# Sixteen late weight products placed one per attention unit, 28 converted expert blocks instead of 24, and a router weight table laid out by partition

## The edit

1. The late products stand at key step 10 of every attention unit, one in each of the 16 units. The first two output projection weight loads now wait for late products 14 and 15, and the addresses of the buffers that follow are exchanged accordingly.
2. 28 expert blocks are converted instead of 24: all of expert 13 and the gate block of expert 21 are added. Two of the casts are issued ahead of the first three, six (20 to 23, 26, 27) behind the late loads 2, 4, 6, 8, 10, 12; the four casts that stood behind the second output projection weight load are no longer there.
3. The router weights are laid out by partition on the host, 2304 contiguous bytes for each, where the DMA before gathered 144 bytes at a time.

```diff
--- before.py
+++ after.py
@@ -43,7 +43,7 @@
     return order
 
 
-CAST = (3, 7, 11, 15, 19, 23, 27, 31)
+CAST = [(x, kind) for x in (3, 7, 11, 15, 19, 23, 27, 31, 13) for kind in range(3)] + [(21, 0)]
 SEQ = tile_order()
 SLOT = [x if what == "expert" else 32 + x for what, x in SEQ]
 
@@ -98,7 +98,7 @@
 AHEAD = 3
 ONES_KT = (9, 11, 13, 15, 17)
 DVE_KT = tuple(kt for kt in range(18) if kt not in ONES_KT)
-LATE_AT = {((3 * i // 2) // 2, 7 if (3 * i // 2) % 2 == 0 else 12): i for i in range(16)}
+LATE_AT = {(i, 10): i for i in range(16)}
 
 
 def prepared_after(u, kt):
@@ -165,7 +165,7 @@
     ln1_b = din("ln1_b", [1, D])
     ln2_w = din("ln2_w", [1, D])
     ln2_b = din("ln2_b", [1, D])
-    w_rt = din("w_rt", [D, 36])
+    w_rt = din("w_rt", [128, 16 * 36])
     b_rt = din("b_rt", [1, 36])
     ew = {k: din("ew_" + k, [ROWS, 2048]) for k in KINDS}
     ident_in = din("ident", [128, 128])
@@ -176,7 +176,7 @@
     tabs = din("tabs", [128, NTAB])
     out = nc.dram_tensor("out", [NTOK, D], F32, kind="ExternalOutput")
     h2d = nc.dram_tensor("h2d", [NTOK, D], BF16, kind="Internal")
-    ewc = nc.dram_tensor("ewc", [3 * len(CAST) * 128, 8192], BF16, kind="Internal")
+    ewc = nc.dram_tensor("ewc", [len(CAST) * 128, 8192], BF16, kind="Internal")
     y2d = nc.dram_tensor("y2d", [2 * NTOK, D], F32, kind="Internal")
 
     base = (nc.sbuf_base + 63) // 64 * 64
@@ -302,7 +302,7 @@
     SUMD = [tile("sumd%d" % i, kb_of[n], [512], F32) for i, n in enumerate(("XiF", "XiB"))]
     SHL2 = [tile("shl2_%d" % i, kb_of["SF0"] + 2 * i, [2, 512]) for i in range(2)]
     rec = tile("rec", kb_of["SB0"], [512], F32)
-    wo = [tile("wo%d" % i, 155 - 16 * i, [16, 512]) for i in range(2)]
+    wo = [tile("wo%d" % i, 139 + 16 * i, [16, 512]) for i in range(2)]
     acc = [tile("acc%d" % t, kb, [2048], F32) for t, kb in enumerate((171, 179, 187, 195, 113, 121, 129, 33))]
     xr = [tile("xr%d" % i, 105 + 2 * i, [512], F32) for i in range(2)]
     tmpo = [tile("tmpo%d" % i, 109 + 2 * i, [512], F32) for i in range(2)]
@@ -316,8 +316,8 @@
     shs = tile("shs", kb_of["mtmp0"], [2, 16])
     L1B = tile("L1B", 41, [2048], F32)
     L1W = tile("L1W", 49, [2048], F32)
-    nb = [tile("nb%d" % i, 155 + 4 * i, [2048]) for i in range(3)]
-    sqj = tile("sqj", 167, [2048])
+    nb = [tile("nb%d" % i, 139 + 4 * i, [2048]) for i in range(3)]
+    sqj = tile("sqj", 151, [2048])
     nT = [tile("nT%d" % i, kb_of[n], [16, 128]) for i, n in enumerate(("SF0", "SB0"))]
     BST = tile("bst", kb_of["sbc"] + 2.625, [8, 4, 6], F32)
     LGT = tile("LGT", 203, [8, 36], F32)
@@ -340,7 +340,7 @@
     OVB = tile("OVB", 107, [NOVER, 32], F32)
     BV = tile("BV", kb_of["SF0"], [16, 5, NTILE])
     hoj = tile("hoj", kb_of["XiF"], [2048])
-    ring = [tile("ring%d" % i, kb, [16, 512]) for i, kb in enumerate((73, 89, 139, 155, 41))]
+    ring = [tile("ring%d" % i, kb, [16, 512]) for i, kb in enumerate((73, 89, 155, 139, 41))]
     xg = [tile("xg%d" % i, kb_of[n], [2048]) for i, n in enumerate(("XiF", "MT"))]
     xgT = [tile("xgT%d" % i, kb_of[n], [16, 128]) for i, n in enumerate(("SF0", "SB0"))]
     sgt = [tile("sgt%d" % i, kb, [512], F32) for i, kb in enumerate((137, 203))]
@@ -402,9 +402,11 @@
             e.dma_start(out=row(wvB[1], 8192), in_=laid_out(w_states, 3, 8192)).then_inc(S["d_wv1"], up("d_wv1", "B", by=16))
             def cast(c):
 
-                x, kind = CAST[c // 3], c % 3
+                x, kind = CAST[c]
                 e.dma_start(out=laid_out(ewc, c, 8192), in_=laid_out(ew[KINDS[kind]], x, 8192)).then_inc(S["d_cast"], up("d_cast", "cast", c, by=16))
 
+            cast(24)
+            cast(25)
             for c in range(3):
                 e.wait_ge(S["d_xo1"], at("d_xo1", "xo", 3 + 2 * c))
                 cast(c)
@@ -460,13 +462,12 @@
             e.memset(qrT[64:128, :, :], 0.0).then_inc(S["pool"], up("pool", "qrT0"))
             for i in range(2, 16):
                 load_late(i)
+                if i % 2 == 0 and i < 14:
+                    cast((20, 21, 22, 23, 26, 27)[i // 2 - 1])
             for cb in range(4):
-                e.wait_ge(S["pe"], at("pe", "late", 15 - cb) if cb < 2 else at("pe", "F", cb - 2, 7))
+                e.wait_ge(S["pe"], at("pe", "late", 14 + cb) if cb < 2 else at("pe", "F", cb - 2, 7))
                 s = "d_wo%d" % (cb % 2)
                 e.dma_start(out=row(wo[cb % 2], 8192), in_=laid_out(w_o, cb, 8192)).then_inc(S[s], up(s, "wo", cb, by=16))
-                if cb == 1:
-                    for c in range(20, 24):
-                        cast(c)
 
             last_row, last_token, last_choice = e.to_reg(ROWS // 4 - 1), e.to_reg(NTOK - 1), e.to_reg(2 * NTOK - 1)
 
@@ -476,10 +477,10 @@
                 if u >= 5:
                     n2, k2 = divmod(u - 5, 3)
                     e.wait_ge(S["pe"], at("pe", ("gate", "up", "down")[k2], n2) if k2 < 2 else at("pe", "down", 4 * n2 + 3))
-                if x in CAST:
-                    if x == CAST[0] and kind == 0:
+                if (x, kind) in CAST:
+                    if (x, kind) == CAST[0]:
                         e.wait_ge(S["d_cast"], C.now("d_cast"))
-                    e.dma_start(out=row(ring[r], 8192), in_=laid_out(ewc, 3 * CAST.index(x) + kind, 8192)).then_inc(S[s], up(s, "unit", u, by=16))
+                    e.dma_start(out=row(ring[r], 8192), in_=laid_out(ewc, CAST.index((x, kind)), 8192)).then_inc(S[s], up(s, "unit", u, by=16))
                     return
                 e.dma_start(out=row(ring[r], 8192), in_=laid_out(ew[KINDS[kind]], x, 8192)).then_inc(S[s], up(s, "unit", u, by=16))
 
@@ -585,7 +586,7 @@
             e.dma_start(out=G1[:, :], in_=bass.AP(b_ada, 2 * 2048, [[0, 128], [1, 2048]])).then_inc(S["d_G1"], 16)
             e.dma_start(out=G2[:, :], in_=bass.AP(b_ada, 5 * 2048, [[0, 128], [1, 2048]])).then_inc(S["d_G2"], 16)
             e.wait_ge(S["pe"], at("pe", "Ev", 7, 4))
-            e.dma_start(out=wrf[:, :, :], in_=bass.AP(w_rt, 0, [[36, 128], [128 * 36, 16], [1, 36]])).then_inc(S["d_wr"], 16)
+            e.dma_start(out=row(wrf, 576), in_=laid_out(w_rt, 0, 576)).then_inc(S["d_wr"], 16)
             for n in range(32):
                 cb, t = divmod(n, 8)
                 if n == 0:
@@ -995,9 +996,8 @@
                         e.wait_ge(S["dve"], at("dve", "Ev", h, kt // 4))
                     if kt == 0 and u >= 2:
                         e.wait_ge(S["dve"], at("dve", "mix", u - 2))
-                    for at_kt in (7, 12):
-                        if kt == 0 and (u - 1, at_kt) in LATE_AT:
-                            e.wait_ge(S["dve"], at("dve", "lateD", LATE_AT[(u - 1, at_kt)]))
+                    if kt == 0 and u:
+                        e.wait_ge(S["dve"], at("dve", "lateD", u - 1))
                     e.wait_ge(S["act"], at("act", "exp", u, kt))
                     p = PE_P[(u * 18 + kt) % 8]
                     m = e.matmul(ps[bO][:, :], lhsT=vh[h % 2][:, kt, :], rhs=p[:, :], start=(kt == 0), stop=(kt == 17))
@@ -2220,8 +2220,7 @@
         "w_o": _blocks(f("w_o")[0], [np.arange(cb * 512, (cb + 1) * 512) for cb in range(4)]),
         "ln1_w": f("ln1_w")[0][None], "ln1_b": f("ln1_b")[0][None],
         "ln2_w": f("ln2_w")[0][None], "ln2_b": f("ln2_b")[0][None],
-        "w_rt": np.ascontiguousarray(np.concatenate(
-            [f("router_group_w")[0]] + [f("router_expert_w")[0][g] for g in range(4)], 1)),
+        "w_rt": _blocks(np.concatenate([f("router_group_w")[0]] + [f("router_expert_w")[0][g] for g in range(4)], 1), [np.arange(36)]),
         "b_rt": np.ascontiguousarray(np.concatenate(
             [f("router_group_b")[0].reshape(-1), f("router_expert_b")[0].reshape(-1)])[None]),
         "ew_gate": _by_partition(f("expert_w_gate")[0].reshape(32, D, 512)),
```

## What the kernel has to compute

```python
mod_x = jnp.split(jax.nn.silu(c) @ w_ada + b_ada, 6, axis=-1)
qr, kr, vr, gr, cq, ckv, kpe = split_projection(modulate(x, mod_x[0], mod_x[1]) @ w_in)
...
att = block_attention(q, jnp.concatenate([k_ctx, k_lat], 2), jnp.concatenate([v_ctx, v_lat], 2))
mix = jnp.concatenate([ret, from_heads(att)], -1) @ w_o
h = layer_norm(DEEPNORM_ALPHA * x + mod_x[2][:, None] * mix, ln1_w, ln1_b)
y = moe(modulate(h, mod_x[3], mod_x[4]))
x_out = layer_norm(DEEPNORM_ALPHA * h + mod_x[5][:, None] * y, ln2_w, ln2_b)
# moe: top-1 group of 4, top-2 experts of 8 in it, for each expert
hid = silu(t @ w_gate) * (t @ w_up)      # 2048 -> 512
y += (hid * gate) @ w_down               # 512 -> 2048
```

## Where the time went without the edit

| | us |
|---|---|
| Time, median of 3 runs (2703.47 to 2739.64) | 2707.4 |
| The profiled execution's own time | 2692.13 |
| Span of the profiled execution, core 0 (the slowest) | 2690.6 |
| Spans of all cores | 2603.0 to 2690.6 |
| TensorE busy (share of the span) | 1707.9 (63%) |
| VectorE busy | 1132.2 (42%) |
| ScalarE busy | 758.5 (28%) |
| Chain that ended last: PE / DMA / VectorE | 37% / 32% / 13% |
| `ewc` casts, issue to landing, median by kind | 45.1, 53.6, 48.9 |
| `wrf` from `w_rt` (288 KB), issue to landing | 56.6 |
| Late weight block, issue to landing, median | 16.8 |

### Its profile

One profiled execution on the slowest core, in us unless ns is written; L12 is line 12 of the kernel. 1 busy time (PEld: TensorE's weight loads), 2 busy tenths in 40 slices (PEclk: granted clock), 3 DMA queues, 4 the chain that ended last, 5 costly groups with the idle time before them and its releaser, 6 DMA issues.

```text
span 2690.6 us, 30164 instructions; the slowest of 8 cores (2603.0 to 2690.6 us)
## 1 busy us (share of the span) xinstructions
PE 1707.9 (63%) x9564; PEld 822.6 (31%) x9564; DVE 1132.2 (42%) x2401; ACT 758.5 (28%) x1593; POOL 253.4 (9%) x328
## 2 busy tenths in 40 slices
PE   1259977788868888886426545657474656656620
PEld 1225453344334443432222212323132222222210
DVE  4254424455556777845762212223121312222248
ACT  3313533444445555510342101111011111111113
POOL 0000000000001000000001111112021111111100
PEclk9579989989989999998757778878687878778865
DMA  8994899989898775994658999999999999999975
GB/s 220 178 187 92 154 133 125 135 113 126 119 146 151 126 124 97 132 144 109 120 132 138 229 173 175 215 178 221 184 226 175 233 167 233 176 208 185 205 280 208
DMA packets 60152, 448.76 MB, mean 167 GB/s; under 512 B 22496, under 2 KB 22496, under 8 KB 30304
## 3 DMA queue, kind: packets, MB, share of 16 engines
q0 software_dynamic: 44688, 387.82, 80.9%
q1 hardware_dynamic: 15312, 59.02, 6.5%
HBM read 901.09 MB, written 112.20 MB: 377 GB/s over the span
## 4 chain that ended last, share of the span: by engine, by line
PE 37%; DMA 32%; DVE 13%; issue 6%; another core or an unknown queue 6%; ACT 4%; DVEq 0%; POOL 0%; SPq 0%; ACTq 0%; POOLq 0%
PE ps L651 11%; DMA ring<-ew_gate 10%; DMA ring<-ewc 9%; PE ps L1106 5%; PE ps L1121 4%; PE ps L1100 4%; DMA ring<-ew_down,oix 3%; DMA xr<-x_own 2%; DMA wada<-w_ada 2%; DVE rec L1825 2%; PE ps L985 2%; PE ps L986 2%; PE ps L1003 2%; DMA wkvD<-w_own 2%
## 5 line engine op out<-in xcount | busy, mean ns | idle before, releaser
L1121 PE MATMUL ps<-ring,hidT 128*128 128x512 bf16 x752 | 225.0, 466 | 207.9 <-DMA ring<-ew_down 171.6
L1106 PE MATMUL ps<-ring,xgT 128*128 128x512 bf16 x752 | 226.7, 469 | 176.1 <-DMA ring<-ew_up 139.4
L2052 DVE TENSOR_TENSOR hid<-ps,sgt 128x512 bf16<-128x512 f32 x47 | 32.5, 691 | 634.4 <-PE ps L1106 634.4
L1424 ACT ACTIVATE xgT<-ps,modsT 128x128 bf16<-128x128 bf16 x376 | 136.2, 467 | 413.2 <-PE ps L1091 413.2
L1100 PE MATMUL ps<-ring,xgT 128*128 128x512 bf16 x752 | 193.8, 417 | 77.5 <-DMA ring<-ew_gate 56.7
L2063 DVE SCALAR_TENSOR_TENSOR yt<-ps,gsl,G 128x512 f32<-128x512 f32 x188 | 136.9, 747 | 219.6 <-PE ps L1121 216.2
L1378 ACT ACTIVATE pt<-ps 128x512 bf16<-128x512 f32 x288 | 165.1, 599 | 138.9 <-PE ps L986 115.5
L1432 ACT ACTIVATE sgt<-ps 128x512 f32<-128x512 f32 x47 | 28.1, 597 | 598.6 <-PE ps L1100 598.6
L1121 PEld LDWEIGHTS ps<-ring,hidT 128*128 128x128 bf16 x752 | 82.4, 115 | 335.5 <-issue 294.7
L1106 PEld LDWEIGHTS ps<-ring,xgT 128*128 128x128 bf16 x752 | 84.8, 116 | 315.6 <-issue 267.1
L1100 PEld LDWEIGHTS ps<-ring,xgT 128*128 128x128 bf16 x752 | 77.9, 105 | 188.6 <-issue 118.4
(11 more groups left out here) (380 smaller groups left out, 2632.1 us busy)
## 6 DMA issues: line engine op xcount, KB each, us to landing
ring<-ew_gate POOLq DMA_DIRECT2D x24, 2048.0 KB
ring<-ew_up POOLq DMA_DIRECT2D x24, 2048.0 KB
ring<-ew_down POOLq DMA_DIRECT2D x24, 2048.0 KB
ring<-ewc POOLq DMA_DIRECT2D x24, 2048.0 KB
wlate<-w_late POOLq DMA_DIRECT2D x16, 2048.0 KB, 16.8
wada<-w_ada POOLq DMA_DIRECT2D x16, 1024.0 KB, 23.1
ewc<-ew_gate POOLq DMA_DIRECT2D x8, 2048.0 KB, 45.1
ewc<-ew_up POOLq DMA_DIRECT2D x8, 2048.0 KB, 53.6
```

What stands on the lines that cost most here:

```text
L1106: m = e.matmul(ps[3][:, :], lhsT=xgT[n % 2][:, kc, :], rhs=ring[r][:, kc, :], start=(kc == 0), stop=(kc == 15))
L1121: m = e.matmul(ps[5 + q % 3][:, :], lhsT=hidT[n % 2][:, fc, :], rhs=view(ring[r], fc * 2048 + nb_ * 512, [[1, 512]]), start=(fc == 0), sto ...
L1424: a(e.activation(out=xgT[n % 2][:, kc, :], in_=psb[0][:, kc * 128:(kc + 1) * 128], func=AF.Identity, scale=modsT[:, 3, kc:kc + 1], bias=mo ...
```

## Measured

Change in run time: -1.2%.

The changed kernel takes 2670.2 us (median of 4 runs, 2663.0 to 2671.8), the kernel before 2705.4 us in the same runs. The ratio is 0.9878, 95% interval [0.9842, 0.9914]: about 33 us faster, inside the range that was given, and by less than 2%. The ratio is taken from the fast runs alone, so it is not quite that of the two medians.

The account below looks back on a forecast made before the run. The prediction took DMA to bound the experts and PE to bound attention, with VectorE's waits holding up the output projection. Its terms, 16 + 18 + 10 - 3 = 41 us faster, gave 2666 us, with a range of 2638 to 2698.

Parts of the forecast that it names:

- the experts: Expert stretch: four more converted blocks, one and a third experts at about 10 us each, gain 14 to 18 us, taken as 16.
- the output projection F: Output projection: VectorE's waits for router weights (19.2 us) and xr (28.5 us) both go; 18 us of these 47 gained.
- attention: Attention stage: at step 10 the 20.6 us of waits for mixT go, a few short waits return; net gain 10 us.
- the start: Before attention: the two casts put first take DMA time beside the x loads; 2 to 5 us lost, 3 in the sum.
- The strongest way to the other side: Attention and output projection: software queue falls behind, about 14 late products wait 6 us each, casts spill; +84 against -34, 2755 us.

## Afterwards

### Why the prediction was right in its range, and where its steps missed

In what follows a unit is one of the 16 pieces of attention, the late products are the 16 modulation products between its matmuls, each with a 2 MB weight block to load, and a cast is the copy of one expert weight block to bf16, from HBM to HBM. The prediction said 2666 us, 41 us under the time before, from 16 us in the experts, 18 in the output projection F and 10 in attention, less 3 at the start. Measured were 2670.2 us against 2705.4, and with the interval of the ratio the gain is 23 to 43 us. Of the four steps two held, F (19 us) and, in mechanism, the experts (14 us by the two profiles, 20 to 24 by the other profiles on record); attention gave at most 3 us instead of 10, and the start cost 6 to 14 instead of 3. Both misses go the same way, and the stretches of the two profiles indeed add up to less than was forecast: 26 us on core 0 (2690.6 to 2664.4), and 19 us in the mean of the cores. The profiled execution of the kernel before was one of its quicker ones (2692.1 us against a median of 2705.4), so the closeness of 2666 to 2670 is partly chance.

**The main cause.** The gain has two sources. F shrank from 131.8 to 112.9 us (mean of the cores), because the four HBM to HBM casts no longer lie on it; and the experts, whose pace the DMA sets (share 0.96), shrank by 14 us against the profile before and by 22 us against the changed kernel with 24 blocks. Against this stand 6 to 14 us lost before attention. The place of the late products is what makes the first possible without loss. With the four casts moved among the late loads but the products left in twelve units, F was 113.2 us, yet attention grew from 345.4 to 385.1 us and the kernel was 0.8% slower than before. With the products moved and the casts left, attention was 342.7 us, F 186.1 us, and the kernel 1.6% slower. With both, the router table in long rows and still 24 blocks, it was 0.5% faster; with 28 blocks 1.2%. The long rows alone changed nothing in the time (ratio 1.0021 [0.9997, 1.0045]).

**Experts: the right mechanism, the size if anything too small.** The step took the difference of two waits, 13.0 us for an f32 expert's up and down blocks and 2.8 us for a converted one, times one and a third experts. The two slowest cores went from 1167 and 1162 to 1147 us, so 20 and 15 us; in the mean the two kernels with 28 blocks have 1106 and 1103 us, the five others with 24 blocks 1126 to 1128 and the kernel before 1120. The prices of the waits stayed as they were (7.3, 6.1 and 2.5 us a block). By the Trainium skill, DMA: Bandwidth & Descriptors, section Bandwidth, each core gets about 358 GB/s when both of an HBM's cores stream; this case's profiles have 377 GB/s, read and written, over the whole span before and 386 after, so the traces do not show that figure as a ceiling, and the measured ones stand.

**Output projection: right size, one of its two causes nearly empty.** The step blamed the router table's 144-byte pieces and the casts together. Moving the casts away was enough. With the casts gone from F and the table still in short pieces, the table landed in 3.5 us and F took 113.2 us; with the long rows but the casts still there the table took 42.0 us, VectorE's wait for the rows of x (`xr`) rose from 24.2 to 45.2 us on the same core, F took 125.5 us and the time did not fall (ratio 1.0021 [0.9997, 1.0045]). So most of the 56.6 us to landing in the kernel before came from the casts in flight; the short pieces had some 15 us in it (53.9 to 60.2 us on the eight cores with them, 40.3 to 44.9 without), and only beside the casts. That 18 of the 47 us of VectorE's waits would reach PE was sized rightly for the mean of the cores (18.9 us); on core 0, where F fell by 26 us, PE's own waits for VectorE had been

```profile
PE ps L1032 <- DVE tmpo L1883: 20.4, 1, 20.4
...
PE ps L1039 <- DVE tmpo L1883: 2.8, 1, 2.8
```

**Attention: the step that failed.** It counted 20.6 us of PE waits for mixT (attention's output, which the late product at key step 7 waited for) as time to be won, and took off about half for late loads. The waits went, and 32.1 us of waits for qnh and vh, two other tiles that VectorE writes, stood where 14.8 had been, with attention at 343.8 against 345.4 us; with the place changed alone, 342.7. VectorE is busy for 265 and 262 us of this stretch before and after, so its work is the same; that PE merely met it at another point is how we read this, and no run changed VectorE's work to show it.

**The strongest way to the other side was real, but shut off by the change's own first part.** The prediction feared that the software queue falls behind, each of some 14 late products waits 6 us for its block, the casts still spill into F, and 2755 us follow. (It took off 18 us for F all the same, though F gains nothing when the casts lie on it, and its terms give 2757.) In the changed kernel PE waited for no late block; a block landed in 22.5 us in the median on core 0 (16.8 before) and had two units, about 44 us, for it. With the late products back in twelve units and all else as in the change, the queue did fall behind: attention 405.8 us, 2722 us in all, with five waits for late blocks, 52.8 us together, on core 0, fewer and longer ones than feared, and F at 113.5 us, with nothing spilled. The prediction's sum has no term for what the place of the products is worth to the DMA, and with six casts among the loads it is worth 62 us of attention. Two late loads and a cast need 45 us at a full DMA (share 1.01). In the changed kernel they have two attention units, 43 to 46 us; with sixteen loads in twelve units they have one and a half, about 34 us, and the four units behind have no late block to load.

**Start: too small.** It was given 2 to 5 us for two casts beside the x loads. The stretch to attention grew by 14 us; with nothing but two such casts added to the kernel before it grew by 12 us. Over all profiles, three with these casts and five without, the difference is 11 us in the mean, and 6 to 14 between single ones. The DMA share of core 0 from 160 to 300 us rose from 0.68 to 0.94, so there was room for much of the bytes; but the x loads that wait in the same time are short and in a chain (a cast tied to the fourth was issued at 255.0 us instead of 242.8, the third cast at 314.1 instead of 299.0), and the weights `wc` behind it came too late by 9.5 us for PE on core 0, a wait that the kernel before did not have. That the two casts lengthen the stretch is shown by adding them alone. How the delay reaches PE is read from the traces only in part: with the two casts alone the wait for `wc` on core 0 was 2.7 us. The time of that experiment (ratio 1.0027 [0.9972, 1.0082]) doesn't settle the cost, the stretch does.

What stays open is how much the four added blocks are worth in the end: the stretches give 14 to 24 us in the experts against 6 to 14 us at the start. The changed kernel with 24 blocks has a ratio of 0.9947 [0.9913, 0.9982] and with 28 one of 0.9878 [0.9842, 0.9914], and the spans of cores 0 to 3 average 2628 and 2617 us, which speaks for about 10 us net; but these are different groups of runs. The place of the late products together with the four moved casts accounts for the first 0.5%, and that part is shown.

### What to carry to other kernels

Background transfers cost here where the foreground's own loads stood densest. So spread the foreground loads evenly over the compute that hides them first, and only then fill the gaps: neither move paid alone (+1.6% and +0.8%), and together they did. Compare for each stretch the time that all of its transfers need at full DMA share (here 45 us for two loads and a cast) with the time of the compute beside them, not the single transfer's time to landing. And when a small load lands late, look at what else is in flight before reshaping it, and before counting a short wait of PE as gain ask whom it waits for next: here 20.6 us of waits for one tile went, 17 us came back for two others, and attention kept its length.

### What the runs showed of the hardware that was not expected

A 288 KB load in 144-byte pieces landed in 3.5 us with no cast in flight, and a load of the same bytes in 2304-byte rows took 42.0 us while four 2 MB casts from another queue were in flight (in the short pieces beside the casts: 53.9 to 60.2 us). With four such casts at the start of the output projection VectorE waited up to 75.8 us for one 256 KB load, although that load was issued on SyncE's queue and the casts on GpSimd's: the other queue did not protect it. Two 1 MB loads of norm weights stand in SyncE's queue just behind the first of the xr loads and ahead of the rest; beside the casts they took 70.4 and 98.0 us, and with the casts moved away 6.3 and 8.3, so the whole of that queue was held up.
